# Attention products with the values: two heads at once, one per half of TensorE's columns

## What was changed

`mix(j)` now handles heads 2j and 2j+1 together: the even head's tiles go to rows 0 to 63 and the odd head's to rows 64 to 127, alternating tile by tile, each half accumulating over all nine tiles. It runs in heads 2, 4 and 6 and after the last. The turned probabilities have two buffers; the second one lies where `gsq` was, which has moved behind it. ScalarE evicts all 128 rows at once into `oT[:, j]`; `mix_odd` and GpSimd's additions are gone. VectorE clears the last tile of the second buffer as well.

```diff
+MIXED_IN = range(2, FH, 2)
 for _h in range(FH):
-    TURNS += [("ga", _h), ("gb", _h)] + ([("mix", _h - 1)] if _h else []) + [(x, 0) for x in FOX_PIECES.get(_h, [])]
-TURNS += [("mix", FH - 1)]
+    TURNS += [("ga", _h), ("gb", _h)] + ([("mix", _h // 2 - 1)] if _h in MIXED_IN else []) \
+        + [(x, 0) for x in FOX_PIECES.get(_h, [])]
+TURNS += [("mix", PAIRS - 1)]
...
-        probs, pt = put("probs", [P, NS]), put("pt", [P, TILES, P])
+        probs, pt_even = put("probs", [P, NS]), put("pt_even", [P, TILES, P])
...
+        pts = [pt_even, put("pt_odd", [P, TILES, P])]
...
-            def add_halves(h):
-                rows = head_rows(h)[0]
-                pool.wait_ge(sem("mix_halves"), h + 1)
-                pool.wait_ge(sem("turn_read"), READ["mix", h])
-                pool.tensor_tensor(oT[rows, h // 2, 0:P], oT[rows, h // 2, 0:P], mix_odd[rows, :], ALU.add)\
-                    .then_inc(sem("mix_added"), 1)
-                pool.wait_ge(sem("mix_added"), h + 1)
...
-            def mix(h):
-                out = turn(("mix", h))
-                pe.wait_ge(sem("pt_act"), h + 1)
-                pe.wait_ge(sem("pt_dve"), 2 * h + 2)
+            def mix(j):
+
+                out = turn(("mix", j))
+                pe.wait_ge(sem("pt_act"), 2 * j + 2)
+                pe.wait_ge(sem("pt_dve"), 4 * j + 4)
                 for t in range(TILES):
-                    ins = mm(out[DH * (t % 2):DH * (t % 2) + DH, 0:P], vt[:, h // 4, t, DH * (h % 4):DH * (h % 4) + DH],
-                             pt[:, t, :], start=(t < 2), stop=(t >= LAST - 1))
+                    for e in range(2):
+                        h = 2 * j + e
+                        ins = mm(out[DH * e:DH * e + DH, 0:P], vt[:, h // 4, t, DH * (h % 4):DH * (h % 4) + DH],
+                                 pts[e][:, t, :], start=(t == 0), stop=(t == LAST))
                 turn_done(ins)
...
-                if h > 0:
-                    mix(h - 1)
+                if h in MIXED_IN:
+                    mix(h // 2 - 1)
...
-                if h > 0:
-                    act.wait_ge(sem("turn_full"), TURN_OF["mix", h - 1] + 1)
-                do(pt[:, 0:4, :], psum[:, 3, :].rearrange("p (t n) -> p t n", t=4), ACT.Copy).then_inc(sem("pt_act"), 1)
-
-            def mixed_values(h):
-
-                rows, others = head_rows(h)
-                act.wait_ge(sem("turn_full"), TURN_OF["mix", h] + 1)
-                if h > 0:
-                    act.wait_ge(sem("mix_added"), h)
-                do(mix_odd[rows, :], psum[others, turn_bank(("mix", h)), 0:P], ACT.Copy).then_inc(sem("mix_halves"), 1)
-                read(("mix", h), oT[rows, h // 2, 0:P], ACT.Copy, rows, P)
+                if h > 1:
+                    act.wait_ge(sem("turn_full"), TURN_OF["mix", h // 2 - 1] + 1)
+                do(pts[h % 2][:, 0:4, :], psum[:, 3, :].rearrange("p (t n) -> p t n", t=4), ACT.Copy).then_inc(sem("pt_act"), 1)
+
+            def mixed_values(j):
+                read(("mix", j), oT[:, j, 0:P], ACT.Copy, width=P)
...
             def turned(h):
-                if h > 0:
-                    dve.wait_ge(sem("turn_full"), TURN_OF["mix", h - 1] + 1)
+                if h > 1:
+                    dve.wait_ge(sem("turn_full"), TURN_OF["mix", h // 2 - 1] + 1)
                 dve.wait_ge(sem("pt_full"), 3 * h + 3)
+                pt = pts[h % 2]
...
+                if h == 1:
+                    dve.wait_ge(sem("turn_full"), TURN_OF["gss1", 0] + 1)
+                    step(ve.memset(pts[1][:, LAST, :], 0.0))
```

More of the change, by code:

```diff
@@ L268, in build @@
         vc = put("vc", [P, NPAGE, FW])
-        mix_odd = put("mix_odd", [P, P])
         gains = put("gains", [P, EAGER, 2])
@@ L332, in build @@
         put = over(RAW, top[0] - RAW)
-        gsq, grs = put("gsq", [P, GH, N]), put("grs", [P, GH, N])
+        grs = put("grs", [P, GH, N])
+        qs, ql = [put(f"qs{i}", [P, P], F32R) for i in range(2)], [put("ql_even", [P, P], F32R), ql_odd]
+        before_gsq = size([P, GH, N]) + 3 * size([P, P])
+        gsq = put("gsq", [P, GH, N])
         gsc, st = put("gsc", [P, GH, P]), put("st", [P, 2, GDV])
-        qs, ql = [put(f"qs{i}", [P, P], F32R) for i in range(2)], [put("ql_even", [P, P], F32R), ql_odd]
+        put = over(RAW + before_gsq, top[0] - RAW - before_gsq)
+        pts = [pt_even, put("pt_odd", [P, TILES, P])]
         put = over(RAW, top[0] - RAW)
@@ L579, in _ @@
                     pool.wait_ge(sem("vc_low"), p + 1)
-                add_halves(h)
             pool.wait_ge(sem("stored"), 16 * 3)
@@ L1027, in _ @@
             first = [gla_half(0), gla_half(1)]
-            mix(FH - 1)
-            pe.wait_ge(sem("pt_dve"), 2 * FH)
+            mix(PAIRS - 1)
             for m in range(2, 5):
@@ L1032, in _ @@
             pe.wait_ge(sem("turn_read"), len(TURNS))
-            pe.wait_ge(sem("mix_added"), FH)
             for both in first:
@@ L1460, in _ @@
                     beside_bias(2)
-                if h > 0:
-                    mixed_values(h - 1)
+                if h in MIXED_IN:
+                    mixed_values(h // 2 - 1)
                 turned(h)
@@ L1495, in _ @@
                         do(vch[:, p, :], vc[:, p, :], ACT.Copy).then_inc(sem("vc_high"), 1)
-            mixed_values(FH - 1)
+            mixed_values(PAIRS - 1)
             act.preload_act_table_set(LOGS)
@@ L1860, in _ @@
             largest(0)
-            step(ve.memset(pt[:, LAST, :], 0.0))
+            step(ve.memset(pt_even[:, LAST, :], 0.0))
             scaled(0)
```

## The computation

```python
s = jnp.einsum('bqhd,bkhd->bhqk', qi, k).astype(jnp.float32) * scale
s = s + ci[..., None] - c_keys[:, :, None, :]
p = jax.nn.softmax(jnp.where(mask, s, NEG_INF), axis=-1)
o_a = jnp.einsum('bhqk,bkhd->bqhd', p, v)           # the products with the values
...
mixed = jax.nn.sigmoid(ga) * (o_a @ w_pa) + jax.nn.sigmoid(gb) * (o_b @ w_pb)
h = _layer_norm(ALPHA * x + mixed @ w_o, g, b)      # then the SwiGLU feed-forward
```

## The kernel as it stood

| what | value |
|---|---|
| median of 3 runs | 419.78 us |
| the profiled execution | 419.85 us, its span 417.7 us (core 6) |
| TensorE (PE) busy | 402.6 us, 96% |
| VectorE (DVE) busy | 246.2 us, 59% |
| ScalarE (ACT) busy | 180.1 us, 43% |
| GpSimd (POOL) busy | 72.5 us, 17% |
| in the heads, 205.5 to 270 us (64.5 us) | PE 61.94, DVE 58.78, ACT 38.38, POOL 27.46 us busy |

### Profiler output for the unedited kernel

One profiled execution on the slowest core, in us unless ns is written; L12 is line 12 of the kernel. 1 busy time (PEld: TensorE's weight loads), 2 busy tenths in 40 slices (PEclk: granted clock), 3 DMA queues, 4 the chain that ended last, 5 costly groups with the idle time before them and its releaser, 6 DMA issues.

```text
span 417.7 us, 7959 instructions; the slowest of 8 cores (414.7 to 417.7 us)
## 1 busy us (share of the span) xinstructions
PE 402.6 (96%) x3215; PEld 382.2 (92%) x3215; DVE 246.2 (59%) x385; ACT 180.1 (43%) x346; POOL 72.5 (17%) x80
## 2 busy tenths in 40 slices
PE   7899999999999999999999899999999999999993
PEld 4799999998999999999899786999999999999992
DVE  2674002747955750065799998853788566665555
ACT  4545116575443601338756758300654333222240
POOL 0002320032111013434861742000000000000000
PEclk9999999999999999999999999999999999999998
DMA  7993100211584754499999632369929999999601
GB/s 178 312 276 108 53 3 2 56 47 28 189 296 119 205 179 149 111 293 325 332 322 326 239 107 97 103 194 317 346 68 301 311 348 338 334 307 339 226 0 52
DMA packets 25670, 82.89 MB, mean 198 GB/s; under 512 B 4008, under 2 KB 5825, under 8 KB 25506
## 3 DMA queue, kind: packets, MB, share of 16 engines
q1 hardware_dynamic: 23122, 75.18, 56.4%
q0 software_dynamic: 2512, 7.20, 5.4%
HBM read 80.97 MB, written 1.40 MB: 197 GB/s over the span
## 4 chain that ended last, share of the span: by engine, by line
PE 86%; DVE 4%; DMA 3%; ACT 2%; issue 2%; POOL 1%; SPq 1%; DVEq 0%
PE psum L820 32%; PE psum L647 6%; PE psum L670 6%; PE psum L672 6%; PE psum L671 6%; DMA kT<-xT 3%; PE psum L1098 2%; PE psum L1100 2%; PE psum L1102 2%; PE psum L901 2%; PE psum L853 2%; PE psum L1018 2%; PE psum L1023 2%; PE psum L892 2%; PE psum L771 2%
## 5 line engine op out<-in xcount | busy, mean ns | idle before, releaser
L670 PE MATMUL psum<-wh,xh 128*128 128x256 f32 (+1 forms) x208 | 59.4, 286 | 0.0
L671 PE MATMUL psum<-wl,xh 128*128 128x256 f32 (+1 forms) x208 | 59.0, 284 | 0.0
L672 PE MATMUL psum<-wh,xl 128*128 128x256 f32 (+1 forms) x208 | 59.0, 283 | 0.0
L820 PEld LDWEIGHTS psum<-x,far 128*128 128x128 f32 x464 | 53.1, 191 | 0.5
L820 PE MATMUL psum<-x,far 128*128 128x129 f32 x464 | 53.4, 274 | 0.0
L670 PEld LDWEIGHTS psum<-wh,xh 128*128 128x128 f32 x208 | 39.2, 188 | 0.1
L671 PEld LDWEIGHTS psum<-wl,xh 128*128 128x128 f32 x208 | 39.2, 188 | 0.0
L672 PEld LDWEIGHTS psum<-wh,xl 128*128 128x128 f32 x208 | 39.2, 188 | 0.0
L820 PE MATMUL psum<-xown,far 128*128 128x129 f32 x288 | 35.1, 276 | 0.0
L1585 DVE TENSOR_TENSOR wl<-raw,wh 128x1024 fp32r<-128x1024 f32 (+1 forms) x20 | 24.2, 1233 | 16.6 <-ACT wh L1163 16.4
L820 PEld LDWEIGHTS psum<-xown,far 128*128 128x128 f32 x288 | 33.4, 191 | 0.4 <-ACT rden L1178 0.2
(11 more groups left out here) (397 smaller groups left out, 908.5 us busy)
## 6 DMA issues: line engine op xcount, KB each, us to landing
far<-w_ffn SPq DMA_DIRECT2D x33, 512.0 KB, 15.3
raw<-w_all SPq DMA_DIRECT2D x19, 512.0 KB, 5.3
far<-w_own SPq DMA_DIRECT2D x18, 512.0 KB, 20.2
far<-w_down SPq DMA_DIRECT2D x17, 512.0 KB, 15.0
near<-w_ffn SPq DMA_DIRECT2D x11, 512.0 KB, 13.5
near<-w_own SPq DMA_DIRECT2D x8, 512.0 KB, 17.4
far<-w_merge SPq DMA_DIRECT2D x6, 512.0 KB, 14.0
far<-w_wo SPq DMA_DIRECT2D x6, 512.0 KB, 3.9
```

Of the source, the lines that this page charges most:

```text
L670: mm(out, xh[:, k, cols_of(t)], high[:, k, :], start=(k == 0), stop=False)
L671: mm(out, xh[:, k, cols_of(t)], low[:, k, :], start=False, stop=False)
L672: last = mm(out, xl[:, k, cols_of(t)], high[:, k, :], start=False, stop=(k == KT - 1))
L820: ins = mm(out, w[:, k, :], x[:, k, :], start=(k == 0), stop=(k == w.shape[1] - 1))
```

## Forecast, written ahead of the run

TensorE and VectorE were both taken as nearly full, TensorE idling only where VectorE is late. VectorE's +0.2 us and TensorE's later +0.55 us gave +0.7 us: 420.5 us, 8 chances in 10 between 419.3 and 421.4.

## Timing with the edit

The kernel now needs 0.83% more time.

The changed kernel takes 423.63 us (median of 10 executions) against 419.82 us of the kernel before: ratio 1.0083, 95% interval 1.0063 to 1.0102. It is slower by 3.8 us, where +0.7 us was forecast. Without its one, of 447.06 us, the changed kernel has a median of 423.51 us and a range of 421.76 to 424.7 us.

A forecast was written before the change was run, and what follows sets the result against it.

The forecast's parts named there:

- The wait for VectorE was taken as free: Heads 1 and 5: TensorE's gain, 1.23 us of products per head, only lengthens its wait for VectorE ahead of the scores.
- The wait at the turning of head 4: TensorE's idle time for VectorE ahead of the turning of head 4, read as 1.04 us in the kernel before.
- +0.2 us for VectorE's chain: Ahead of 245.79 us: one more clearing, and a wait in head 2 for longer products and later scores; estimated +0.2 us.
- The two later waits for VectorE: TensorE idle for VectorE ahead of the scores of the heads after head 4's turning: 0.60 and 0.86 us.
- the whole gain of 1.23 us of head 5: Head 5 loses its products, 1.23 us; this only lengthens TensorE's wait for VectorE at 245.79 us.
- The sum without the clock: Over the eight heads: VectorE's shift of +0.2 us, then +0.55 us from 245.79 us on; given as +0.7 us.
- +0.55 from there: From 245.79 us on, changes in the products' time: +0.89 - 1.23 + 0.89 = +0.55 us, with TensorE the limit.
- The cost of the products: Products with the values: an estimated 2.12 us for two heads paired, instead of 2.46 us.
- The strongest way to the other side: GpSimd's additions slow VectorE; without them TensorE keeps its 1.4 us: 418.4 us. Faster by over 0.2% had chance 0.2.

The follow-up runs named there:

- the three experiments that had only 0 to 1.4 us of wait at the first place: Changed kernel with unused products in both waits (first try), the second alone, the first alone: 446.29, 445.92, 447.4 us, on a chip with lowered clocks.

## Afterwards

### Why the prediction was wrong

The main cause is TensorE's clock. The change bunches the products with the values into every other head, and so makes two of TensorE's waits for VectorE long: 1.1 us where there was none, ahead of the scores of head 3, and 2.3 us where there were 1.04, ahead of the turning of head 4. At their end the granted clock fell from 1.00 to 0.50 (2.4 to 1.2 GHz) for some 3 us, in six and in four of eight cores of the profiled execution, at 1.35 to 1.66 us a time, and once for twice as long, at 3.0 us. The time is that of the slowest core, which by its mean clock mostly has two falls: 423.63 us against 419.82. With products that nobody reads put into these two waits, and all else of the change left in, the clock stayed up in the heads of every core and the kernel took 419.92 us beside 419.93 of the kernel before (ratio 1.0003, 0.9984 to 1.0022). With nothing of the change in it, the kernel before took 421.28 us (ratio 1.0033, 1.0015 to 1.005) once its wait of 1.04 us was made 2.2 us long.

The Trainium skill, in "TensorE: Matmul & The Clock Gate" (Part 1: The HAM clock gate), says that a gate lets all or half of TensorE's clock pulses through, by how busy it has lately been. This case's traces agree: 1.00 and 0.50 are the levels around these waits. The Trainium skill, in the same page (HAM oscillation), shows a kernel in which TensorE waits some 3 to 5 us for DMA and starts cold behind each wait. Here waits of 1.1 and 2.3 us were enough in some of the cores, and the measurement decides.

Point by point:

- **The wait for VectorE was taken as free: the step that failed.** The prediction said that what TensorE gains where VectorE is late "only lengthens the wait". For the wait itself that nearly held: with the kernel before's wait made 1.1 us longer, cores that kept their clock took 63.51 us from the scores of head 2 to the panels behind the last products, and 63.1 (five cores) or 64.0 (three) before. But a longer wait has a price behind it, 1.63 and 1.66 us in one core of the changed kernel, and this term was not in the sum. In the heads the clock before was 1.00 with waits up to 1.04 us, which says nothing of a wait twice as long; that it can fall the profile before did show, in the last of its 40 slices (an 8), where TensorE idles: its last product in core 6 ends at 410.92 us, and from 414 us on the clock is 0.50.
- **The wait at the turning of head 4 was not sized.** It grew by 1.24 us in a core that kept its clock, read from the scores of head 2: TensorE arrives 0.42 us earlier and VectorE's copy ends 0.82 us later. The prediction had +0.2 us for VectorE's chain. The row behind most of it is the scaling of the probabilities, which took 0.76 us before and 1.61 us now (the instruction behind it gains 0.27 back). GpSimd's copy of the next bias used to be held up by an addition; now it runs at the same time as the scaling. Core 3, timelines of DVE and POOL, before and then after:

```profile
227.24 0.76 DVE L1851 TENSOR_SCALAR probs<-probs,rinv 128x1044 f32<-128x1044 f32 x1
...
234.28 1.25 DVE L1786 TENSOR_TENSOR ql_even<-qT,qs 64x128 fp32r<-64x128 f32 x1
...
227.76 0.56 POOL L564 TENSOR_TENSOR oT<-oT,mix_odd 64x128 f32<-64x128 f32 x1 [5.45 <-ACT oT L1178]
228.39 1.05 POOL L572 CAST kbias<-kT 64x1044 fp32r<-64x1044 f32 x1
230.53 4.86 POOL L577 TENSOR_TENSOR vcl<-vc,vch 128x512 fp32r<-128x512 f32 x3 [1.09 <-ACT vch L1495]
```

```profile
227.24 1.61 DVE L1844 TENSOR_SCALAR probs<-probs,rinv 128x1044 f32<-128x1044 f32 x1
228.77 0.28 DVE L1851 TENSOR_SCALAR sg<-sg 128x258 f32<-128x258 f32 x1
...
232.76 1.64 DVE L1776 TENSOR_TENSOR ks<-kT,ks 64x1044 fp32r<-64x1044 f32 x1
234.42 0.28 DVE L1778 TENSOR_TENSOR ql_even<-qT,qs 64x128 fp32r<-64x128 f32 x1
```

```profile
227.24 1.05 POOL L570 CAST kbias<-kT 64x1044 fp32r<-64x1044 f32 x1 [4.58 <-PE psum L853]
229.34 3.95 POOL L575 TENSOR_TENSOR vcl<-vc,vch 128x512 fp32r<-128x512 f32 x3 [1.05 <-ACT vch L1487]
```

- **The two later waits for VectorE did not behave as read.** The one of 0.60 us, ahead of the scores of head 6, vanished: VectorE's two subtractions for that head took 2.07 and 1.25 us in core 3 before, with GpSimd's three subtractions beside them, and take 1.64 and 0.28 us now, since GpSimd starts earlier and is done at about 233.3 us. The one ahead of the scores of head 7 was to take in the whole gain of 1.23 us of head 5; it was 0.86 us in the core that the prediction was read from and none in core 3, and is 0.40 us in every core now. In core 3 some 0.7 us of the gain reach the panel behind it. The Trainium skill, "GPSIMD Engine Reference" (1. Specifications), says that GpSimd shares its SBUF interfaces with VectorE and that instructions of VectorE with two SBUF inputs contend with it; the rows of the two subtractions agree. No run takes GpSimd's work away alone, so this cause of the two times is read from what ran side by side.
- **The sum without the clock was too high for the core it was worked out on.** Forecast +0.2 us up to the scores of head 7, +0.55 from there, in all +0.75, given as +0.7. With its clock kept, core 3 of the changed kernel takes 63.71 us for the stage. That is 0.63 us more than the same core before (+0.29 up to the scores of head 7, +0.34 behind them), but 0.25 us less than the core that the prediction was read from (63.96 us). With the waits filled the kernel took 0.0 us more and not 0.7. That core 3 comes near the forecast is luck: it had no wait there before that could take anything in. Core 3 was 1.06 us late at the gates of head 5 on the way and made most of that up in head 5, where the products are gone. The kernel with its waits filled comes back to the time before and no further: what pairing saves lies where TensorE waits for VectorE.
- **The cost of the products was right:** two heads at once take 2.1 us (218.06 to 220.18 in core 3), forecast 2.12, and two single heads took 2 x 1.23.
- **The strongest way to the other side** was that VectorE's chain, free of GpSimd's additions, lets TensorE keep 1.4 us. Without the falls the time was 419.92 us, so at most a few tenths of that came.

### What to carry to other kernels

Where an engine waits for another, work taken from ahead of the wait can be worse than worth nothing: on TensorE a wait that grows can cost its clock, here 1.35 to 1.66 us for most falls behind waits of 1.1 and 2.3 us, and on eight cores the slowest one pays. Keep TensorE's work even between its waits, or fill a wait with products that nobody reads, and look at the granted clock of every core in short stretches, not at its mean, which only went from 0.995 to 0.984.

### What the runs showed of the hardware that was not expected

- The fall is not certain. In one execution of the changed kernel all eight cores had the same waits of 1.1 and 2.3 us; six fell behind the first, four behind the second, two never. The times are spread wider as well: 421.8 to 424.7 us, where the kernel before has 419.3 to 420.3.
- The length of the wait does not decide alone. A wait of 1.1 us ahead of the scores of head 3 brought the fall in six of eight cores, and one of 1.04 us ahead of the turning of head 4 in none. In the three experiments that had only 0 to 1.4 us of wait at the first place, 6 of the 13 cores with 0.3 to 0.8 us fell, one of them behind 0.31 us. Ahead of the first place TensorE ran very small products (8x8 and 128x2, until 213.45 us in core 0), ahead of the other a whole panel of gates. With these small products and no wait behind them no core of the kernel before fell. Whether they matter beside the wait was not tried.
- Without its eight additions of 0.4 to 0.6 us, GpSimd's other work moved against VectorE's, and one VectorE instruction went from 0.76 to 1.61 us while another went from 1.25 to 0.28 us, each time longer where GpSimd ran beside it.
